# Two pairs of up chunks with eight products in place of three

**Trace summary.** One profiled execution on the slowest core, in us unless ns is written; L12 is line 12 of the kernel. 1 busy time (PEld: TensorE's weight loads), 2 busy tenths in 40 slices (PEclk: granted clock), 3 DMA queues, 4 the chain that ended last, 5 costly groups with the idle time before them and its releaser, 6 DMA issues. The chain is left out here.

```text
span 2580.1 us, 38551 instructions
## 1 busy us (share of the span) xinstructions
PE 2512.9 (97%) x13686; PEld 2210.9 (86%) x13686; DVE 1566.4 (61%) x3084; ACT 1335.4 (52%) x2950; POOL 1134.9 (44%) x1019
## 2 busy tenths in 40 slices
PE   7899899999999999999999999999999999999999
PEld 6799789998788888888889999989987888888887
DVE  5799787762655545589851114656437454556986
ACT  5678676662344344444455556767524444444443
POOL 3034455422467777600124444556216777773000
PEclk9999999999999999999999999999999999999999
DMA  6000000021122322264631110333302222233556
GB/s 214 17 34 25 30 5 10 12 80 50 49 74 74 98 74 78 95 227 151 191 133 41 49 50 21 80 93 80 128 17 74 74 82 90 74 98 130 185 167 200
DMA packets 113404, 222.83 MB, mean 86 GB/s; under 512 B 12400, under 2 KB 49440, under 8 KB 111680
## 3 DMA queue, kind: packets, MB, share of 16 engines
q1 hardware_dynamic: 113216, 220.37, 26.7%
HBM read 174.13 MB, written 36.76 MB: 82 GB/s over the span
## 5 line engine op out<-in xcount | busy, mean ns | idle before, releaser
L907 PE MATMUL banks<-XH,WH 128*128 128x512 f32 x608 | 236.5, 389 | 0.0
L907 PE MATMUL banks<-XH,WL 128*128 128x512 f32 x608 | 236.5, 389 | 0.0
L907 PE MATMUL banks<-XL,WH 128*128 128x512 f32 x608 | 236.5, 389 | 0.0
L814 POOL TENSOR_TENSOR WL<-WRB,WH 128x512 fp32r<-128x512 f32 x108 | 141.6, 1320 | 91.6 <-ACT WH L703 82.4
L703 ACT ACTIVATE WH<-WF 128x512 fp32r<-128x512 f32 x76 | 48.1, 632 | 251.6 <-POOL WF L827 251.6
L907 PE MATMUL banks<-XQH,WH 128*128 128x512 f32 x456 | 177.4, 389 | 0.0
L907 PE MATMUL banks<-XQH,WL 128*128 128x512 f32 x456 | 177.4, 389 | 0.0
L907 PE MATMUL banks<-XQL,WH 128*128 128x512 f32 x456 | 177.4, 389 | 0.0
L814 POOL TENSOR_TENSOR WL<-WR,WH 128x512 fp32r<-128x512 f32 x98 | 128.8, 1325 | 73.8 <-ACT WH L703 73.8
L1682 DVE TENSOR_SCALAR QVAR<-SSQ 128x4 f32<-128x4 f32 x64 | 23.4, 365 | 194.9 <-ACT JUNK L1405 194.9
L907 PEld LDWEIGHTS banks<-XH,WH 128*128 128x128 f32 x608 | 114.1, 188 | 23.9
(11 more groups left out here) (514 smaller groups left out, 8128.0 us busy)
## 6 DMA issues: line engine op xcount, KB each, us to landing
WF<-in_down SPq DMA_DIRECT2D x110, 256.0 KB, 2.7
WR<-in_up SPq DMA_DIRECT2D x44, 512.0 KB, 5.0
WRB<-in_up SPq DMA_DIRECT2D x44, 512.0 KB, 4.4
hidden<-Y SPq DMA_DIRECT2D x44, 512.0 KB, 6.3
HT<-HC SPq DMA_DIRECT2D x224, 64.0 KB, 2.0
SA<-in_down SPq DMA_DIRECT2D x44, 256.0 KB, 3.0
SB<-hidden SPq DMA_DIRECT2D x44, 256.0 KB, 3.0
QWR<-in_qkv SPq DMA_DIRECT2D x7, 1536.0 KB, 6.7
```

The lines of the kernel that those rows point to most:

```text
L814: pool.tensor_tensor(out_, src, hi.bitcast(F32), ALU.subtract).then_inc(signal, 1)
L907: mm = pe.matmul(bank(p, to), w[:, n % SLOTS, b * P:(b + 1) * P], x[:, b, :], start=(first and b == 0 and w is WH and x is XH[i]), stop=(b ...
```

**Old kernel.**

| | us |
|---|---|
| time, median of 3 | 2585.24 (2582.27 to 2588.23) |
| the profiled execution's own time | 2581.87 |
| its span | 2580.1 |
| TensorE matmul busy | 2512.9 (97% of the span) |
| VectorE busy | 1566.4 (61%) |
| ScalarE busy | 1335.4 (52%) |
| GpSimd busy | 1134.9 (44%) |
| eight-product matmuls (line 897) waiting, both layers | 2.9 for GpSimd |
| seven-product matmuls (line 907) idle before | 0.0 |

**Reference program.**

```python
def conv_ffn(h, w_up, conv_w, conv_b, w_down):
    u = h @ w_up                      # (1024 x 1024) @ (1024 x 5632)
    y = conv_b
    for j in range(CONV_WIDTH):       # 3 taps over positions
        y = y + conv_w[j] * _shift(u, CONV_WIDTH - 1 - j)
    a, g = jnp.split(y, 2, axis=-1)
    return (jax.nn.silu(g) * a) @ w_down
...
h = h + conv_ffn(rmsnorm(h, ffn_norm_g[i]), w_up[i], conv_w[i], conv_b[i], w_down[i])
```

**Patch.** The third pair of each layer goes from eight products to seven. The eight-product order is shortened to two pairs and, for pair 1, begins its second position half earlier; the T sums' high parts on ScalarE, weight sums and low parts on GpSimd, and low parts on VectorE are put in a new order; the product waits for each T operand's low parts on its own, where one wait for all of them stood before.

```diff
-FIRST = 3
+FIRST = 2
...
 CLASSIC_ORDER = ([(0, q, k) for q in (0, 1) for k in (0, 1)] + [(1, 0, k) for k in (0, 1)]
-                 + [(0, q, k) for q in (2, 3) for k in (0, 1)] + [(1, q, k) for q in (1, 2, 3) for k in (0, 1)]
-                 + [(2, q, k) for q in (2, 3, 0, 1) for k in (0, 1)])
+                 + [(0, q, k) for q in (2, 3) for k in (0, 1)] + [(1, q, k) for q in (2, 1, 3) for k in (0, 1)])
...
             classic_high(1, 2, 3)
-            classic_high(2, 0, 1)
+            weights_high(2, 0)
             bias(0, 1)
             bias(0, 0)
+            weights_high(2, 1)
+            act.wait_ge(product_done, classic_done(1, 2, 1))
+            t_high(T1, t_dve, 0)
+            silu(0)
+            t_high(T2, t_dve, 4)
+            weights_high(2, 2)
             t_high(T3, t_pool, 0)
-            silu(0)
+            weights_high(2, 3)
             t_high(T4, t_dve, 8)
-            classic_high(2, 2, 3)
-            weights_high(3, 0)
+            weights_high(2, 4)
             bias(1, 1)
-            bias(1, 0)
-            weights_high(3, 1)
-            silu(1)
-            act.wait_ge(product_done, classic_done(2, 2, 1))
-            t_high(T1, t_dve, 0)
-            t_high(T2, t_dve, 4)
-            weights_high(3, 2, 3, 4)
-            bias(2, 1)
-            weights_high(3, 5)
+            weights_high(2, 5)
             for p in range(FIRST, LAST):
...
-            classic_low(2, 0, 1)
+            weights_low(FIRST, 0)
+            first_sums(FIRST)
+            weights_low(FIRST, 1)
+            second_sums(FIRST)
+            weights_low(FIRST, 2)
             for b in range(4):
-                subtract(XL[T3][:, b, :], b + 1, TF[T3][:, b, :], XH[T3][:, b, :], t_lo_pool, t_hi)
-            classic_low(2, 2, 3)
-            for p in range(FIRST - 1, LAST):
-                if p >= FIRST:
-                    weights_low(p, 5, 6)
+                subtract(XL[T3][:, b, :], 8 + b + 1, TF[T3][:, b, :], XH[T3][:, b, :], t_lo_pool, t_hi)
+            weights_low(FIRST, 3, 4)
+            for p in range(FIRST, LAST):
+                weights_low(p, 5, 6)
                 weights_low(p + 1, 0)
...
             def product(p, k, to, i, first):
                 n = pair_slot(p) + k
                 pe.wait_ge(w_lo, n + 1)
+                if p == FIRST and i in (T1, T2, T3, T4):
+                    pe.wait_ge(*{T1: (t_lo, 4), T2: (t_lo, 8), T3: (t_lo_pool, 4), T4: (t_lo, 12)}[i])
...
             for p, q, k in CLASSIC_ORDER:
-                if (p, q, k) == (2, 2, 0):
-                    pe.wait_ge(gated, 1)
                 classic(p, q, k)
...
-            pe.wait_ge(t_lo_dve, 12)
-            pe.wait_ge(t_lo_pool, 4)
             for p in range(FIRST, FCH):
                 seven(p)
...
             gate_taps(0)
             value_taps(0)
+            t_low(T1, 0)
             gate(0)
-            t_low(T4, 4)
-            gate_taps(1)
-            value_taps(1)
-            gate(1)
-            t_low(T1, 8)
-            t_low(T2, 12)
+            t_low(T2, 4)
+            t_low(T4, 12)
             for p in range(FIRST, LAST):
```

More of the change, by code:

```diff
@@ L479, in ffn_phase @@
         x_scaled, x_hi, x_lo_pool, x_lo_dve = sem("x_scaled"), sem("x_hi"), sem("x_lo_pool"), sem("x_lo_dve")
-        t_dve, t_pool, t_hi, t_lo_dve, t_lo_pool = (sem("t_dve"), sem("t_pool"), sem("t_hi"), sem("t_lo_dve"),
-                                                    sem("t_lo_pool"))
+        t_dve, t_hi, t_lo, t_pool, t_lo_pool = sem("t_dve"), sem("t_hi"), sem("t_lo"), sem("t_pool"), sem("t_lo_pool")
         product_done, copied, mixed = sem("product_done"), sem("copied"), sem("mixed")
@@ L991, in t_low @@
                     dve.tensor_tensor(XL[i][:, b, :], TF[i][:, b, :], XH[i][:, b, :].bitcast(F32),
-                                      ALU.subtract).then_inc(t_lo_dve, 1)
+                                      ALU.subtract).then_inc(t_lo, 1)
             def u2(p):
```

**Predicted.** TensorE was taken to bound the stretch; a late VectorE mix costs 5.8 us of wait per layer, leaving 3.2 us net after the saved product, 6.4 us in two layers: 2591.5 us forecast, range 2580 to 2595 us.

**Outcome.** Change in run time: +0.45%.

The changed kernel is slower: 2595.53 us (median of 6) against 2582.66 us for the kernel before (median of 6, the three from ahead of the prediction among them), ratio 1.0045 with a 95% interval of 1.0032 to 1.0058. Ratios here compare the means of all executions, so they differ a little from the quotient of two medians. Single executions of either kernel scatter by several us, the kernel before from 2582.07 to 2588.23 us in the first set, so the traces carry the finer accounting.

What follows compares the result with a forecast made beforehand.

Steps and rivals of the forecast that it cites:

- The gain: TensorE, two layers: one product of twelve matmuls fewer per layer, 2.72 us each, 5.4 us less, 2579.8 us if nothing waits.
- VectorE's path to the mix: VectorE before the first seven-product pair's mix, second layer: low parts, gate, taps and mix from 1976.9 end at 2003.4.
- The wait: TensorE, first seven-product pair: sixth product, due at 1997.6, waits for VectorE's first mix at 2003.4, 5.8 us late.
- The sum: First seven-product pair ends 3.2 us later per layer, 6.4 us in two layers, saved products already taken off.
- two more products end the pair: TensorE after the mix at 2003.4: two more products end the pair at 2008.9, where it ended at 2005.7.
- The way to the other side: VectorE: T2's and T4's low parts at 2.49 us per four, mix 8 us earlier, no wait, 2579.8 us; faster given 0.12.
- The time: Whole kernel: 2591.5 us, range 2580 to 2595; chances 0.12 faster, 0.36 same, 0.52 slower.

**Why the prediction was right in direction and short in size.**

The main cause of the slower kernel: in each layer's first seven-product pair TensorE stands idle for 5.1 us, because VectorE reaches too late that pair's first mix, the addition of products for which the sixth product waits. It does so because its eight subtractions for the low parts of T2 and T4, which stand ahead of the mix in program order, run beside GpSimd's subtractions at 1.66 us each. With eight of GpSimd's subtractions there cut from 512 to 8 columns, the same eight VectorE instructions took 5.65 us in place of 13.30, the wait was gone and the kernel took 2576.81 us, 0.19% below the kernel before (interval 0.06 to 0.32%).

- *The gain, 2.72 us for the product saved in each layer, 5.4 us in all.* Right. With the wait gone the stretch from the up-projection's start to the end of its seven-product pairs was 2.76 us shorter than before in the second layer.
- *VectorE's path to the mix: four low parts of T1 in 4.6 us, the gate in 1.2, eight low parts at 1.7 us each, taps and gate in 6.35, the mix in 0.7.* Right, term by term: 4.69, 1.21, 13.30 for the eight (13.6 forecast), 6.34 (2002.63 to 2008.97) and 0.68; the forecast had read the last from another addition of the same size. The Trainium skill, on the page "SBUF — State Buffer", section "Who interferes with whom", says that a VectorE instruction with two SBUF inputs contends with a GpSimd instruction that reads SBUF. The trace agrees, with 1.66 us in place of 0.62. The Trainium skill, in the section "Summary: rules for kernel authors" of the same page, says that in this case the second one to issue fully blocks until the first finishes. Taken over their lone durations that would make each pair of instructions last 0.62 + 1.27 = 1.9 us, an estimate, and the measured 1.66 to 1.71 us is less.
- *The wait, 5.8 us per layer.* Nearly right: 5.14 us in the second layer.
- *The sum, 3.2 us later per layer and 6.4 us in all.* Too small: the two layers' up-projections measured 8.8 us, in each of two traces of the changed kernel. The step that failed is the one from the mix to the end of the pair, "two more products end the pair": it priced these 24 matmuls at 5.4 us, and from 2009.71 on they took 7.2 us. Behind the wait the granted clock was at its lower level of 1.2 GHz, with the first eight matmuls 0.43 us apart in place of 0.227. The lower clock cost 1.6 us (369.09 us for 1620 matmuls, against 367.50 with the clock at its upper level behind a wait of 3.0 us), and the stop itself 0.3 us. So the sum for the second layer is 5.14 + 1.6 + 0.3 - 2.72 = 4.3 us, and 4.27 us was measured. With the wait filled by 20 throw-away matmuls, and the mix as late as ever, the clock stayed up and the kernel took 2587.48 us against 2591.64 for the changed kernel on the same chip: by the medians the clock's share is 4.2 us, by the two traces 3.3 us. The Trainium skill, on the page "TensorE: Matmul & The Clock Gate", section "Part 1: The HAM clock gate", says that the throttled clock is the default state and that activity releases it; the traces agree, in that the clock was down after an idle stretch (0.53 from 2009.70 to 2013.10) and rose again under dense matmuls (0.99 from there on).
- *The way to the other side: the low parts of T2 and T4 at their free rate of 0.62 us each, no wait, and 5.4 us less time.* It did not come about in the kernel, but the run with narrow GpSimd subtractions made it so, and it ended where the forecast had put it: 0.19% below the kernel before, 5.4 us being 0.21%.
- *The time, 2591.5 us in a range of 2580 to 2595.* In the first set of executions the kernel took 2595.53 us, 0.5 us above the range and 11.7 us above the kernel before by the means (interval 8.3 to 15 us). A second set gave 2591.64 us, and an interval of 3.9 to 9.8 us. The 6.4 us of the forecast lie within the second interval and not the first; it is the traces, with 8.8 us, that show the sum short.

The rest of the first set's difference is not the up-projection's. In its pair of traces the spans differ by 11.3 us: 8.8 in the two up-projections, 4.2 more ahead of them and 1.6 less between them, in phases with the same code. The early 4.2 us were also in the run with narrow subtractions and not in a second trace of the changed kernel. Where they were, the granted clock between 290 and 325 us was 0.90, and 1.00 where they were not; why it differs from execution to execution was not followed.

**What to carry to other kernels.**

When work is taken off the bound engine at the head of a pipelined stretch, count what must now be done ahead of the first dependent instruction on every engine, in program order, at the rate which the trace shows for that company: the same subtraction took 0.62 us alone and 1.66 us beside GpSimd. Reordering alone need not help, since with the mix put ahead of T4's low parts, and all work kept, the wait only passed to these low parts (4.5 us in place of 5.1) and the kernel took 2596.93 us. To an idle stretch of TensorE add the slower clock behind it, here 1.4 to 2.8 us after waits of 4.5 to 5.1 us; a wait of 3.0 us did not bring it.

**What was not expected of the hardware.**

TensorE's granted clock was at its lower level behind waits of 5.1 and 4.5 us, and not behind waits of 3.0 us and 0.6 us. The lower level lasted for 7 to 14 matmuls, 14 of them with the mix put ahead of T4's low parts (2007.77 to 2013.45), so what it cost differed between executions: 1.6, 2.0 and 2.8 us in the second layer of three traces, against 367.50 us for the same matmuls at the upper level. Two engines that slow each other need not do so to the full sum of their durations: VectorE's 0.62 us and GpSimd's 1.27 us made 1.66 to 1.71 us together. And a VectorE subtraction made small is not thereby quick: of two with 8 columns in place of 512, with GpSimd's at full width, one took 0.15 us and the other 1.25 us.
